# A two-layer hybrid decoder step: the depthwise convolutions run three chunks behind their GLU instead of two

### Which function is being tuned?

```python
c_val, c_gate = jnp.split(h_c, 2, axis=-1)
conv, conv_rows = causal_depthwise_conv(c_val * jax.nn.sigmoid(c_gate), conv_prefix, c_w_dw, c_b_dw)  # width 31
y_c = jnp.einsum('btc,cd->btd', jax.nn.silu(layer_norm(conv, c_ln_g, c_ln_b)), w_c_out)
# branch A: u, v = split(gelu(h_a)); y_a = (u * chunk_spatial_mix(layer_norm(v))) @ w_a_out
# branch B: y_b = multiscale_pool(h_b) @ w_b_out
merged = gates[..., 0, :] * y_a + gates[..., 1, :] * y_b + gates[..., 2, :] * y_c
x = layer_norm(alpha * x + merged @ w_out)
ffn = (silu(x @ w_gate) * (x @ w_up)) @ w_down
x = layer_norm(alpha * x + ffn)
```

### What does the change do?

The convolution of chunk ch - 3, not of ch - 2, is issued behind the products of chunk ch, with its eviction on ScalarE and its sums on VectorE; the last three, not the last two, follow the first chunks of branch U. `diag(ch)` moves one chunk later. `conv_sums` moves from behind chunk 2 of branch U to behind chunk 4, and the square root on ScalarE from behind chunk 3 to behind chunk 5. `mix_bias` stays behind chunk 5. No buffer is added.

```diff
--- before.py
+++ after.py
@@ -495,8 +495,8 @@
                                2 * p + cc, bi, among=range(6) if first and i == 0 else None)
                     if first and i == 0:
                         column_sums(*at, 2)
-                    if kg == "cg" and not first and (s, bi) == ("v", 2) and 2 * p + cc >= 2:
-                        conv_pe(l, 2 * p + cc - 2)
+                    if kg == "cg" and not first and (s, bi) == ("v", 2) and 2 * p + cc >= 3:
+                        conv_pe(l, 2 * p + cc - 3)
                 slots.give(full, kg, l, p)
                 slots.give(full, kv, l, p)
 
@@ -527,9 +527,9 @@
                         up_product(panel(16, 256, "au", l, p), cc, *x_in(l), bi, blocks(l)[bi], "au", l, ch, bi)
                     if cc == 1:
                         slots.give(full, "au", l, p)
-                    if ch < 2:
-                        conv_pe(l, 6 + ch)
-                    if ch == 2:
+                    if ch < 3:
+                        conv_pe(l, 5 + ch)
+                    if ch == 4:
                         conv_sums(l)
                     if ch == 5:
                         mix_bias(l)
@@ -786,8 +786,8 @@
                         if first and cc == 1 and bi < 2:
                             for g in range(4 * bi, 4 * bi + 4):
                                 affine(*at, 2, g)
-                    elif kg == "cg" and not first and bi == 2 and 2 * p + cc >= 2:
-                        conv_evict(l, 2 * p + cc - 2)
+                    elif kg == "cg" and not first and bi == 2 and 2 * p + cc >= 3:
+                        conv_evict(l, 2 * p + cc - 3)
 
             def branch_u(l):
                 for ch in range(8):
@@ -796,9 +796,9 @@
                         act.activation(out=uT[:, ch, c0:c0 + n], in_=ps[banks.of("au", l, ch, bi)][:, 0:n], func=AF.Gelu,
                                        bias=PV(l, PV_BIN + ch), scale=1.0).then_inc(us.sem, us.up(l, ch, bi))
                         banks.give(us, "au", l, ch, bi)
-                    if ch < 2:
-                        conv_evict(l, 6 + ch)
-                    if ch == 3:
+                    if ch < 3:
+                        conv_evict(l, 5 + ch)
+                    if ch == 5:
                         for bi, (c0, n) in enumerate(blocks(l)):
                             W.wait_ge(var, var.at(l, bi))
                             act.activation(out=accq[:, c0:c0 + n], in_=accq[:, c0:c0 + n], func=AF.Sqrt, bias=epsT[:, 0:1],
@@ -1064,9 +1064,10 @@
                         if s == "v":
                             glu(l, ch, bi)
                             if bi == 2:
-                                if ch >= 2:
-                                    conv_dve(l, ch - 2)
-                                diag(l, ch)
+                                if ch >= 3:
+                                    conv_dve(l, ch - 3)
+                                if ch >= 1:
+                                    diag(l, ch - 1)
 
             def conv_norm(l, chs):
                 lo = low(l)
@@ -1076,6 +1077,8 @@
                     dve.tensor_tensor(out=c, in0=c, in1=accq[:, lo:T], op=ALU.mult).then_inc(cn.sem, cn.up(l, ch))
 
             def branch_u(l):
+                conv_dve(l, 5)
+                diag(l, 7)
                 conv_dve(l, 6)
                 conv_dve(l, 7)
                 for bi, (c0, n) in enumerate(blocks(l)):
```

### What did one profiled run look like?

The page is one execution under the profiler, slowest core; times in us unless marked ns, Lnnn a source line. Parts: engine busy times, 40 slices in busy tenths (PEclk is TensorE's granted clock), DMA queues, the critical chain, the costliest instruction groups (busy, mean ns, idle before and its releaser), DMA issues.

```text
span 4025.2 us, 66241 instructions; the slowest of 8 cores (3993.1 to 4025.2 us)
## 1 busy us (share of the span) xinstructions
PE 3888.9 (97%) x26829; PEld 2508.3 (62%) x26844; DVE 1170.7 (29%) x2046; ACT 771.4 (19%) x1341; POOL 471.0 (12%) x664
## 2 busy tenths in 40 slices
PE   6999999999999999999969999999999999999997
PEld 3665566666666666666646656666666666666664
DVE  1455422222611211211343554222225112112116
ACT  0234111111400000000232441111234000000114
POOL 0000000004400000000520000000053000000025
PEclk9999999999999999999989999999999999999998
DMA  9641643447333433434285525444554443434442
GB/s 160 149 99 32 110 79 66 77 85 160 68 70 71 83 62 75 79 64 79 48 163 152 108 48 110 72 79 79 103 125 78 80 85 64 82 67 73 84 74 86
DMA packets 79658, 354.91 MB, mean 88 GB/s; under 512 B 10912, under 2 KB 24480, under 8 KB 52640
## 3 DMA queue, kind: packets, MB, share of 16 engines
q0 software_dynamic: 46912, 279.04, 38.8%
q1 hardware_dynamic: 32448, 71.63, 6.2%
HBM read 607.22 MB, written 28.07 MB: 158 GB/s over the span
## 4 chain that ended last, share of the span: by engine, by line
PE 90%; DMA 5%; DVE 2%; SPq 1%; issue 1%; POOL 0%; ACT 0%; DVEq 0%; POOLq 0%; ACTq 0%
PE ps L463 56%; PE ps L656 19%; PE ps L634 8%; PE ps L578 3%; DMA a<-gdr 1%; PE ps L484 1%; DMA a<-xp 1%; DMA q<-w_full 1%; DVE a L952 1%; DVE a L943 1%; DMA gdr<-m 1%; SPq L1453 0%; SPq L1498 0%; PE ps L472 0%; PE ps L545 0%
## 5 line engine op out<-in xcount | busy, mean ns | idle before, releaser
L463 PE MATMUL ps<-a,wsl 128*128 128x384 bf16 (+4 forms) x13440 | 2080.6, 314 | 36.9 <-DMA wsl<-w_full 27.4
L463 PEld LDWEIGHTS ps<-a,wsl 128*128 128x128 bf16 x13440 | 1316.0, 98 | 748.7 <-issue 55.2
L656 PE MATMUL ps<-m,wsl 128*128 128x384 bf16 (+2 forms) x4656 | 705.4, 314 | 0.0
L656 PEld LDWEIGHTS ps<-m,wsl 128*128 128x128 bf16 x4656 | 456.6, 98 | 245.4 <-issue 1.3
L1289 DVE TENSOR_TENSOR m<-ps,gsig 128x384 bf16<-128x384 f32 (+2 forms) x264 | 138.3, 524 | 1093.2 <-PE ps L463 1093.2
L463 PE MATMUL ps<-a,q 128*128 128x384 bf16 (+2 forms) x2688 | 432.7, 314 | 10.0 <-DMA q<-w_full 10.0
L751 ACT ACTIVATE gsig<-ps 128x384 f32<-128x384 f32 (+2 forms) x264 | 122.3, 464 | 1538.7 <-PE ps L463 1538.7
L634 PE MATMUL ps<-a,wsl 128*128 128x384 bf16 (+2 forms) x2304 | 393.1, 314 | 9.8 <-DMA wsl<-w_br 9.1
L753 ACT ACTIVATE gsig<-ps,pv 128x414 f32<-128x414 f32 (+2 forms) x336 | 186.6, 556 | 1054.1 <-PE ps L463 1054.1
L463 PEld LDWEIGHTS ps<-a,q 128*128 128x128 bf16 x2688 | 264.1, 98 | 151.3 <-issue 14.9
L1347 POOL DMA_DIRECT2D wsl<-w_full x160 | 85.9, 540 | 1965.6 <-PE ps L463 703.7
(11 more groups left out here) (129 smaller groups left out, 1467.6 us busy)
## 6 DMA issues: line engine op xcount, KB each, us to landing
wsl<-w_full POOLq DMA_DIRECT2D x160, 1024.0 KB, 10.2
q<-w_full POOLq DMA_DIRECT2D x32, 1024.0 KB, 9.8
wsl<-w_down POOLq DMA_DIRECT2D x28, 896.0 KB, 9.0
wsl<-w_br POOLq DMA_DIRECT2D x48, 512.0 KB, 11.9
wsl<-w_down POOLq DMA_DIRECT2D x12, 1024.0 KB, 10.6
a<-gdr SPq DMA_DIRECT2D x32, 270.5 KB, 5.2
a<-xres SPq DMA_DIRECT2D x16, 535.0 KB, 15.9
xdr<-a SPq DMA_DIRECT2D x16, 535.0 KB, 30.8
```

The lines of the kernel that those rows point to most:

```text
L463: ins = pe.matmul(ps[b][:, 0:n], lhsT=Wv[:, k, cc * 128:(cc + 1) * 128], rhs=x_cols(l, at, k, c0, n), start=k == 0, stop=k == 15)
L656: ins = pe.matmul(ps[b][:, 0:n], lhsT=Wd[:, k, cc * 128:(cc + 1) * 128], rhs=src[:, k, c0:c0 + n], start=k == 0, stop=k == K - 1)
```

### What were the times without the change?

| what | value |
|---|---|
| median of 3 runs | 4026.69 us |
| the profiled execution's own time | 4026.86 us |
| its span, slowest of 8 cores | 4025.2 us |
| spans of the other cores | 3993.1 to 4024.4 us |
| TensorE busy | 3888.9 us (97%) |
| VectorE busy | 1170.7 us (29%) |
| ScalarE busy | 771.4 us (19%) |
| GpSimd busy | 471.0 us (12%) |
| chain that ended last, TensorE | 90% |
| chain that ended last, DMA | 5% |

### Did it help?

New time over old: 1.0029, so close to no change.

The changed kernel took 4038.58 us (median of eleven), the kernel before 4028.65 us beside it (median of eleven). In some executions of every version the cores of a die are granted a lower clock and take longer; the ratios and all other times from here on leave those out, which makes the medians 4038.1 and 4027.0 us. The ratio is 1.0029 with a 95% interval of 1.0019 to 1.0039, so the change costs 11 to 12 us. In the profiled executions the cores' spans went from 3993.1-4025.2 us to 4012.2-4035.8 us, their mean from 4009.6 to 4023.4 us.

The account below looks back on a forecast made before the run. The prediction took TensorE, busy 97% of the span, to bound this part of the kernel. Its terms, -14.7 - 4.8 + 16.4 = -3 us, gave 4023 us, with a range of 4008 to 4034 us.

Parts of the forecast that it names:

- The bank wait: First product of branch B, each layer: banks free 32.6 us after the sums, 26 us of work between; +16.4 us in all.
- The GLU copies in branch U: Layer 0: the 5.1 us wait ahead of the last convolution should move to the one before, at 0 us.
- Layer 1's first convolution: Start of layer 1: the next chunk's products, 14.7 us, fill the 30.4 us wait for the GLU copy; -14.7 us.
- Layer 0's front: First convolution of layer 0: its 3.2 us wait and 1.6 us over the usual 3.7 us go; -4.8 us.
- its way to a slower time: Layer 1's added chunk stalls, half of 14.7 us lost, plus a 5 us wait in branch U: about 4036 us.

### Why was the prediction wrong?

The forecast was 4023 us, a small win of 3 us, with 4008 to 4034 us as the range. The measured time was 4038.6 us, 0.29% over the kernel before. The main cause of the loss is a wait for two PSUM banks at the start of branch B, 6.8 us per layer and 8.6 to 9.3 us with the slow clock behind it. With the sums' place alone changed in the kernel before, the kernel became 0.40% slower (0.17 to 0.63%) and showed the same waits of 6.82 and 6.74 us; with the changed kernel kept and only the mix bias done ahead of the normalised chunks on VectorE, the wait was gone and the kernel was 0.34% faster than before (0.06 to 0.63%).

The forecast had this cost. The step that failed most is another one, the waits for the GLU copies in branch U, which it held for neutral: they cost about 7.6 us in the two layers. Waits and other losses behind branch B, 4.9 us, had no term, and the win at the first convolution of layer 1 was about 12 us, not 14.7. On the mean of eight cores, in the profiled executions (us, plus is slower):

| step | forecast | measured |
|---|---|---|
| first convolution of layer 1 | -14.7 | about -12.4 |
| first convolution of layer 0 | -4.8 | about -3.9 |
| waits for GLU copies in branch U, both layers | 0 | about +7.6 |
| waits for the mix bias's banks, both layers | +16.4 | +17.9 |
| later stages of layer 0, branches B and V of layer 1 | 0 | +4.9 |
| end of layer 1 | 0 | -0.4 |
| sum | -3.1 | +13.8 |

The third measured number is what the waits grew by (2.8 and 2.3 us) and what the convolutions behind them took longer than without a wait (1.0 and 1.5 us more than before); the first two are what branches C and U gained as a whole, 8.6 and 0.1 us, with that loss added back. The mean span grew by 13.8 us (the last digit of the sum is rounding).

**The bank wait: right in mechanism, nearly in size.** The step said that the eight banks come round to the mix bias's two at the first product of branch B, that these are free 32.6 us after the sums start, and that 26 us of work lie between: 6.5 us of waiting and 1.7 us of slow clock, 16.4 us in two layers. The trace shows 32.8 us, 6.8 us of waiting, and 17.9 us in all. The granted clock shows where the rest comes from (windows of the changed kernel, core 3, layer 0: stretch, length, TensorE busy, weight loads, VectorE, ScalarE, GpSimd, granted clock, DMA share, GB/s):

```profile
256.00:262.00 6.00, 5.98 (x41) 3.78 (x39) 5.69 (x5) 1.19 (x2) 0.00 (x0) 1.00 0.00 0
262.00:268.00 6.00, 0.00 (x0) 0.00 (x0) 5.79 (x7) 5.68 (x6) 0.53 (x1) 0.67 0.71 126
268.00:272.00 4.00, 3.21 (x10) 1.37 (x11) 3.90 (x9) 0.98 (x1) 0.00 (x0) 0.50 0.38 78
272.00:278.00 6.00, 6.00 (x33) 3.44 (x32) 5.79 (x6) 3.10 (x3) 0.00 (x0) 0.81 0.00 0
```

The clock falls from full (2.4 GHz) to half (1.2 GHz) while TensorE stands, and is still at half when its matmuls start again at 268.8 us. The Trainium skill, "TensorE: Matmul & The Clock Gate", Part 1, says the same: the throttled state is the default and activity releases it. The trace agrees, with 0.50 behind 6.8 us of standing. In the version with the mix bias first, the clock of the same core reads 1.00 in all four of these stretches.

**The GLU copies in branch U: held for neutral, and they are not.** The step said that the 5.1 us wait ahead of layer 0's last convolution would move to the one before, at no cost. It moved and grew: 3.0 us on average before, 5.9 us after in layer 0, where the last convolution still waited too on five cores of eight, and from 0.7 to 3.0 us in layer 1. The copy of chunk 6 can be read only when the convolution of chunk 4 has freed its buffer. Before, a chunk of branch C (15 us) and one of branch U (7.4 us) ran between; now it is two of branch U. On the slowest core its reads were issued at 180.3 us, and two weight panels of 1 MB each at 180.7 us (SPq is SyncE's DMA queue):

```profile
180.34 2.75 SPq L1427 DMA_DIRECT2D a<-gdr  x4
...
183.82 0.39 SPq L1418 DMA_DIRECT2D gdr<-m  x1
205.12 4.27 SPq L1427 DMA_DIRECT2D a<-gdr  x4
```

```profile
180.73 1.05 POOL L1350 DMA_DIRECT2D wsl<-w_full  x2 [36.35 <-PE ps L484]
```

The convolution that needed the reads started at 204.2 us. That the panels slow the reads is an argument from their times; it was not tried. That the tail in branch U makes the cost has a run: with only the first convolution of each layer later and the rest two chunks behind, the waits in layer 0's branch U were 3.2 us, and its branches C and U gained 4.3 us where the changed kernel gained 0.1.

**Layer 1's first convolution: somewhat too large.** The step said that what the convolution waits for is not moved, and that the chunk put ahead of it fills 14.7 of its 30.4 us. The chunk did not run through. TensorE stopped after three of its six blocks, because the GLU of the chunk before was not made and its banks were not free. VectorE stood until the conv vectors were loaded (38 us on the slowest core), and then that GLU waited, 0.3 to 2.4 us on every core, for the store of chunk 0's GLU, which the first convolution's reads wait for too. So half of the chunk filled the gap ahead of the store's landing, and the other half the time in which the copy was read back. Means of eight cores: 30.3 us of waiting for the GLU copy before; after, 17.3 us in the middle of the chunk and 0.7 us at the convolution, and the rest of the chunk ran at a granted clock of 0.50 at first. That nearly all of the 14.7 us was won in spite of the stall is in part luck: the forecast named this stall as its way to a slower time, priced at half of the 14.7 us, and had no reason for leaving it out of the sum. That rival, with 5 us more for a wait in branch U, came to 4036 us, above the range and near the measured time, but it had the sizes otherwise: about 2 us were lost at the stall and 7.6 us in branch U. Which of the two late transfers holds the stall was not tried; by the trace the store came last, so the vectors' load alone, made earlier, would not have ended it sooner.

**Layer 0's front: right on average, within 1 us.** The forecast gave 4.8 us for the first convolution's wait and its slow clock, read from one core. The eight cores waited 0 to 6.1 us, 2.8 on average, and the kernel with the first convolutions alone moved won 4.3 us in branches C and U of layer 0.

**What the sum left out.** The changed kernel lost 2.5 us in the rest of layer 0 and 2.4 us in branches B and V of layer 1. Waits for weight panels grew there: one panel early in layer 0's merge was waited for on four cores of eight before (2.6 us on average) and on all eight after (5.8 us), and a branch panel of layer 1 for 4.7 us instead of 3.4 us, which is about half of the 2.4 us. With the mix bias first, the first of these is 3.0 us. Late sums in the kernel before left it at 2.6 us, so a later clock time alone does not bring it. Why it appears on all cores is open.

### What carries over to other kernels?

When a ring of buffers is shared by all stages, a reduction moved later must be measured against the next time that the ring comes round to a buffer which its chain holds; here the chain was 32.8 us and the work behind it 26 us, and doing the short step that frees the buffers ahead of the long ones (2.2 us of mix bias ahead of the 10 us of four normalised chunks) turned a loss of 0.3% into a win of 0.3%. Work moved into a gap fills it only if its consumers are free in the gap too: ask whether they hang on the transfer that makes the gap, as the GLU here hung on the same store as the convolution's copy. And a lag that pays at the start of a loop need not be kept to its end: with only the first convolution of each layer delayed, branches C and U gained 4.3 us in layer 0 and 8.7 us in layer 1, with 3.2 us of waiting in branch U of layer 0 where the lag kept to the end had 5.9 us.

### What did the runs show of the hardware?

A wait of 6.8 us costs TensorE 8.6 to 9.5 us, since the granted clock is at half when it starts again; in both versions that had the wait, the stage grew by 1.8 to 2.7 us beyond it. A short wait can cost too: in the version with only the first convolutions moved, core 2 waited 1.98 us for a GLU copy in layer 0, the granted clock then read 0.50, and the convolution took 5.44 us; core 6 waited 2.18 us at the same place and its convolution took the usual 3.76 us.

The same kind of transfer landed after very different times. On the slowest core of the changed kernel the store of chunk 7's GLU (issued at 183.8 us, 3 us after two weight panels) held the next item of SyncE's queue until 205.1 us, where in the kernel before the reads of layer 0's last chunk followed their store (issued at 186.3 us, 3 us ahead of two weight panels) at 189.5 us. That the panels make the difference was not tried.
